# Neighbourhood attention: mask addition first on GpSimd, queries and keys of the next pair split a tile earlier on ScalarE

## What was changed

GpSimd's program for the next pair now begins with the wait for the biases and the two mask additions, and then does the low half of the queries, the front and the low half of the keys. ScalarE writes the next pair's high half of the queries in the first tile of a pair and that of the keys in the second, and not in the second and third. This holds in the layer with biases alone. For groups of two tiles (the context) the place is as before.

```diff
@@ GpSimd
                 for g in range(1, len(groups)):
                     p, q_cols, k_cols, _ = groups[g]
+                    if g < banded:
+                        pool.wait_ge(band_loaded[g % 2], 16 * ((g + 1) // 2))
+                        for hd in range(2):
+                            operands.add_window(g % 2, hd).then_inc(windowed, 1)
+                        pool.wait_ge(windowed, 2 * g)
                     if pool_queries:
                         pool.wait_ge(queries_high, g)
                         operands.q_low_plain(g % 2, p, q_cols).then_inc(queries_low, 1)
...
                     if W.loads[g]:
                         pool.wait_ge(keys_high, W.key_loads(g))
                         operands.k_low(W.key_slot[g], p, k_cols).then_inc(keys_low, 1)
-                    if g < banded:
-                        pool.wait_ge(band_loaded[g % 2], 16 * ((g + 1) // 2))
-                        for hd in range(2):
-                            operands.add_window(g % 2, hd).then_inc(windowed, 1)
-                        pool.wait_ge(windowed, 2 * g)
@@ ScalarE
-                        if n == min(1, last - 1):
+                        if n == min(0 if operands.band else 1, last - 1):
                             if g:
                                 act.wait_ge(scored, W.start[g])
                             operands.q_high((g + 1) % 2, p, q_cols).then_inc(queries_high, 1)
-                        if n == min(2, last - 1) and W.loads[g + 1]:
+                        if n == min(1 if operands.band else 2, last - 1) and W.loads[g + 1]:
                             operands.k_high(W.key_slot[g + 1], p, k_cols).then_inc(keys_high, 1)
```

## The computation

```python
def block(j, qb):
    ...
    in_window = ((k_row >= q_rs) & (k_row < q_rs + kh)
                 & (k_col >= q_cs) & (k_col < q_cs + WIN_W))
    ...
    bias = rpb[:, d_row, d_col].astype(jnp.float32)
    logit_lat = jnp.einsum("bqhd,bkhd->bhqk", qb, k_band).astype(jnp.float32) * scale + bias
    logit_lat = jnp.where(in_window, logit_lat, NEG_INF)
    logit_ctx = jnp.einsum("bqhd,bkhd->bhqk", qb, kc).astype(jnp.float32) * scale
    p = jax.nn.softmax(jnp.concatenate([logit_ctx, logit_lat], axis=-1), axis=-1).astype(v.dtype)
    return jnp.einsum("bhqk,bkhd->bqhd", p, jnp.concatenate([vc, v_band], axis=1))
```

## Where the time went without the edit

| of the profile before | value |
|---|---|
| span | 3415.6 us |
| PE, PEld busy | 3210.4 us (94%), 2605.7 us (76%) |
| DVE, ACT, POOL busy | 1500.8 (44%), 1338.8 (39%), 1155.9 (34%) us |
| the eight pairs with biases | about 2242 to 2365 us |
| between 2243 and 2366 us (123.00 us): PE, DVE, ACT, POOL busy | 108.22, 88.46, 87.60, 42.40 us, granted clock 1.00 |
| load of one pair's biases (512 KB), issue to landing | 3.4 us, median |

### Its profile

One profiled execution on the slowest core, in us unless ns is written; L12 is line 12 of the kernel. 1 busy time (PEld: TensorE's weight loads), 2 busy tenths in 40 slices (PEclk: granted clock), 3 DMA queues, 4 the chain that ended last, 5 costly groups with the idle time before them and its releaser, 6 DMA issues. The chain is left out here.

```text
span 3415.6 us, 52216 instructions
## 1 busy us (share of the span) xinstructions
PE 3210.4 (94%) x20854; PEld 2605.7 (76%) x20854; DVE 1500.8 (44%) x2671; ACT 1338.8 (39%) x2452; POOL 1155.9 (34%) x640
## 2 busy tenths in 40 slices
PE   7989999999989999989999999988999998799999
PEld 6857788777657887878787888777878777588787
DVE  4963443117743433131377310257323338833373
ACT  3352333223433333242366312257322237724463
POOL 4531444445414444434201322233234412225302
PEclk9999999999989999989999999999999999999999
DMA  4344222223442222222000111110112200013102
GB/s 146 113 167 174 86 93 93 96 81 121 157 177 87 93 93 96 94 91 90 32 2 14 56 62 62 56 42 14 50 62 84 78 25 1 1 56 102 47 2 75
DMA packets 81815, 262.09 MB, mean 77 GB/s; under 512 B 11936, under 2 KB 13728, under 8 KB 81568
## 3 DMA queue, kind: packets, MB, share of 16 engines
q1 hardware_dynamic: 81568, 258.68, 22.9%
HBM read 239.24 MB, written 2.10 MB: 71 GB/s over the span
## 5 line engine op out<-in xcount | busy, mean ns | idle before, releaser
L166 PE MATMUL ps<-hs,head 128*128 128x512 f32 x4176 | 876.9, 366 | 20.8 <-DVE hs L862 8.7
L166 PE MATMUL ps<-hs,WS 128*128 128x512 f32 x4176 | 869.6, 366 | 7.0 <-POOL WS L147 7.0
L166 PEld LDWEIGHTS ps<-hs,head 128*128 128x128 f32 x4176 | 712.3, 188 | 178.6 <-issue 19.1
L166 PEld LDWEIGHTS ps<-hs,WS 128*128 128x128 f32 x4176 | 714.2, 189 | 151.0 <-POOL WS L147 9.1
L147 POOL TENSOR_TENSOR WS<-W,WS 128x1024 fp32r<-128x1024 f32 x168 | 408.1, 2429 | 630.5 <-ACT WS L139 630.5
L147 POOL TENSOR_TENSOR head<-W,head 128x1024 fp32r<-128x1024 f32 x165 | 398.7, 2416 | 630.3 <-ACT head L139 630.1
L139 ACT CAST WS<-W 128x1024 fp32r<-128x1024 f32 x168 | 175.9, 1047 | 361.8 <-PE ps L166 335.1
L1621 ACT ACTIVATE prob<-ps,low 128x768 f32<-128x768 f32 (+4 forms) x320 | 223.1, 699 | 195.0 <-DVE low L1693 192.8
L1693 DVE TENSOR_REDUCE low<-ps 128x1 f32<-128x768 f32 (+4 forms) x320 | 216.5, 701 | 94.7 <-PE ps L1136 90.3
L1136 PE MATMUL ps<-kk,qq 64*128 64x256 f32 (+3 forms) x2064 | 213.1, 332 | 44.3 <-ACT prob L1353 24.1
L139 ACT CAST head<-W 128x1024 fp32r<-128x1024 f32 x165 | 172.6, 1046 | 202.5 <-PE ps L166 202.3
(11 more groups left out here) (290 smaller groups left out, 3938.5 us busy)
## 6 DMA issues: line engine op xcount, KB each, us to landing
W<-in_stream_dram SPq DMA_DIRECT2D x432, 512.0 KB, 3.5
swap<-prj SPq DMA_DIRECT2D x168, 64.0 KB, 2.1
band<-in_bias_band_dram SPq DMA_DIRECT2D x8, 512.0 KB, 3.4
prj<-prj SPq DMA_DIRECT2D x64, 64.0 KB, 3.0
xT<-in_x_dram SPq DMA_DIRECT2D x4, 512.0 KB, 8.3
W<-in_stream_dram SPq DMA_DIRECT2D x1, 2048.0 KB, 13.5
xT<-turned SPq DMA_DIRECT2D x8, 256.0 KB, 6.6
out_dram<-xT SPq DMA_DIRECT2D x8, 256.0 KB, 2.7
```

Of the source, the lines that this page charges most:

```text
L166: last = pe.matmul(out, a(i), b(j), start=start and n == 0, stop=stop and n == 2)
```

## A guess before measuring

Without the two waits TensorE sets the pace, 13.1 us a pair instead of 15.38; seven starts at 2.13 to 2.3 us save 15 to 16 us, taken as 15 us after small stalls: 3404 us, between 3399 and 3411.

## Timing with the edit

The edit hardly moved the run time (-0.4%).

The changed kernel takes 3405.27 us, the median of four executions (3398.80 to 3406.43), against 3418.30 us for the kernel before beside it (3413.94 to 3419.83): 13.0 us less. The ratio is 0.996, with a 95% interval of 0.9946 to 0.9974. The profiled execution has a span of 3404.6 us, before 3415.6 us.

A forecast was written before the change was run, and what follows sets the result against it.

The forecast's parts named there:

- Two waits at the start of a pair, and TensorE without gaps elsewhere: At each pair's start TensorE waits 0.78 us for keys and VectorE waits for masked biases; over seven, 5.3 and 16.9 us.
- Both come from GpSimd's order: Both waits at a pair's start arise because GpSimd splits late-available queries and keys first and adds the mask last.
- A chain of 9.3 us from the last bias addition of the pair before to the low half of the keys: On GpSimd: biases land after 3.4 us, then 5.9 us of work; ready some 4 us before the next pair opens.
- 15 us from 2.13 to 2.3 us for each of seven starts: Gain at seven pair starts without both waits: 15 to 16 us, less a little for new small stalls.
- The floor of 13.1 us: TensorE's pace for a pair: three tiles at 3.18 us and the edge tile at 3.55 us, against 15.38 us.
- The early splits delaying the exponentials (the way to a slower kernel): ScalarE's splits (0.66 + 0.86 us) delay the first two tiles' exponentials: 10.6 us more, 3430 us; slower had chance 0.01.

## Afterwards

### Why the prediction was right, and where its reasons missed

The measured 3405.3 us lies 1.3 us from the forecast of 3404 us and within the range of 3399 to 3411 us. The main cause of the 13.0 us gained is that a pair of heads now takes 13.45 us instead of 15.38 us, seven times (13.5 us), because a loop from pair to pair has become shorter than the time that TensorE needs for the pair's tiles (it is busy 93.76 of 94.27 us after, 94.67 of 107.78 us before). In the kernel before it ran from a pair's first bias addition through the exponentials of three tiles and the high half of the keys on ScalarE (10.9 us), then the low half of the keys (to 12.8 us) and the mask (to 15.3 us) on GpSimd, and the next pair's first bias addition followed at 15.4 us. ScalarE's splits one tile earlier are enough to end it: with these alone, and the mask still added last, a pair took 13.45 us and the kernel 3402.1 us, at a ratio to before of 0.9960 (0.9946 to 0.9974), the same ratio as the whole change. The number came out closer than the reasons: both edits were made together, so the sum would be the same whichever of them did the work, and the one that the prediction treated as a help was enough by itself.

- **Two waits at the start of a pair, and TensorE without gaps elsewhere: the waits right, the rest not.** The prediction took the wait of TensorE for the keys (5.3 us in seven) and that of VectorE for the mask (16.9 us in seven) as what the change removes. Both are gone from the trace after. It was also right that they don't add up to the gain: they are 22.2 us, and 13.5 us came, mainly because VectorE's wait began before the scores were there. But TensorE had gaps elsewhere: in a pair of the kernel before it also waited 0.77 and 0.53 us with its transposes for ScalarE's copies, which stood behind the late exponential, and the second tile took 4.70 us, where it now takes 3.17 us. This is the way by which the late mask cost time on TensorE.
- **"Both come from GpSimd's order": wrong.** With GpSimd's new order alone a pair took 14.07 us, 9.1 us less over the seven, and TensorE still waited 0.78 us for the keys at a start. With the early splits alone both waits vanished and all 13.5 us came. Either edit shortens the loop, but only ScalarE's is enough, and beside it the order adds nothing (94.30 us for the seven without it, 94.27 us with it). The profile before showed it: GpSimd stood idle 7 us for the queries' high half and 2.4 us for the keys' in each pair, so what it did late, it did late because ScalarE gave it late.
- **A chain of 9.3 us from the last bias addition of the pair before to the low half of the keys: too short, without effect.** It held the load and GpSimd's work alone, on the claim that ScalarE wouldn't hold it up. In the trace the chain took 11.3 us (2255.80 to 2267.12): the biases had landed after 4.2 us and not 3.4 us, and GpSimd waited 1.08 us for the keys' high half. With 2.8 us left before use, this cost nothing.
- **15 us from 2.13 to 2.3 us for each of seven starts: a little too much.** A start gave 1.93 us. The floor of 13.1 us was put together from three tiles at 3.18 us and an edge tile at 3.55 us, but the 3.18 us was read from one tile of a pair with waits, and the tile ahead of it took 4.70 us. At full pace the four tiles take 3.40, 3.17, 3.39 and 3.49 us. In the third of them the second four of eight transposes wait 0.25 us while ScalarE copies the transposed tile before (the copy runs from 2263.88 to 2264.47, the weight loads of the transposes go on at 2264.59):

```profile
2263.88 0.59 ACT L1629 COPY probT<-ps 128x512 f32<-128x512 f32 x1
...
2263.92 0.42 PEld L1588 LDWEIGHTS ps<-const,prob 128*128 128x128 f32 x4
...
2264.59 0.31 PEld L1588 LDWEIGHTS ps<-const,prob 128*128 128x128 f32 x3 [0.25 <-issue]
```

  Fifteen such gaps, 3.6 us together, stand in the waits of the changed kernel. The trace shows the order of these events, and the program has the transposes wait for that copy; that the copy is the cause was read from both, and no kernel was run with a faster one.
- **The early splits delaying the exponentials (the way to a slower kernel): it didn't happen.** After the queries' split ScalarE was still idle for 0.45 us before the next exponential, and after the keys' split the next one started 0.04 us after VectorE had given its maximum (2265.19 to 2265.23).

### What to carry to other kernels

When an engine waits once in each round, follow the waits back until they close into a loop over one round, and add up its legs: what counts is the difference between the loop and the next longest bound, not the sum of the waits. An engine that is late and was idle before its work is late because of its supplier, so look there first: here GpSimd's mask was the last thing waited for, and moving ScalarE's splits gave the whole 13.5 us, moving the mask alone 9.1 us. And judge a reordering by a dose as well: if doubling the moved work costs nothing in the new place and something in the old one, the order has bought slack, even where it bought no time.

### What the runs showed that was not expected

- Work put on a loop isn't paid for in full: 2.6 us more on GpSimd in each pair cost 0.77 us, because 1.3 us went into unused slack, and 0.6 us came back: ScalarE reached the keys' split 6.3 us after the pair's first bias addition and not 6.9 us, as TensorE had gone on while VectorE waited and the second tile's scores were there sooner.
- GpSimd's mask addition now runs beside VectorE's work, where before it ran mostly while VectorE waited for it. Neither became slower. While the mask addition from 2259.96 to 2262.49 ran, two bias additions of VectorE took 427 ns on average and two row maxima 691 ns, where the means of the kernel before are 427 and 692 ns; a mask addition on GpSimd had a median of 1277 ns before and 1282 ns after (1262 to 1294 ns in both). The Trainium skill, page "GPSIMD Engine Reference", section "Specifications", says that GpSimd shares its SBUF interfaces with VectorE and that contention comes with VectorE instructions in a two-port mode or with two inputs in SBUF. VectorE's bias addition has one input in PSUM and its row maximum reads PSUM alone, and the trace agrees with the page: nothing became longer by more than 5 ns. VectorE has no instruction with two inputs in SBUF in this stretch, so the contention itself isn't tried here.
